# Inverse deviations by square root and VectorE reciprocal, an earlier gate product and another order of halves

**Profile.** One profiled execution on the slowest core, in us unless ns is written; L12 is line 12 of the kernel. 1 busy time (PEld: TensorE's weight loads), 2 busy tenths in 40 slices (PEclk: granted clock), 3 DMA queues, 4 the chain that ended last, 5 costly groups with the idle time before them and its releaser, 6 DMA issues.

```text
span 1637.6 us, 23706 instructions
## 1 busy us (share of the span) xinstructions
PE 1560.2 (95%) x8965; PEld 1358.1 (83%) x8965; DVE 1295.6 (79%) x1301; ACT 1061.2 (65%) x971; POOL 100.2 (6%) x155
## 2 busy tenths in 40 slices
PE   7899997999999999999999999999999999999991
PEld 7789997999999997887887887887887887887881
DVE  5786544678546778889889889889889889889887
ACT  4983323766325455777777777777777777777772
POOL 3105100011000011000000000000000000002001
PEclk9999999999999999999999999999999999999996
DMA  9747703689555537999999999999999999999991
GB/s 274 224 129 238 264 2 118 194 270 305 189 177 183 178 130 286 382 366 363 381 365 361 381 365 360 383 365 359 383 364 361 381 363 363 377 367 363 393 360 66
DMA packets 228402, 480.27 MB, mean 293 GB/s; under 512 B 9756, under 2 KB 69164, under 8 KB 228041
## 3 DMA queue, kind: packets, MB, share of 16 engines
q1 hardware_dynamic: 217000, 439.33, 74.9%
q0 software_dynamic: 11344, 40.12, 7.5%
HBM read 452.88 MB, written 26.77 MB: 293 GB/s over the span
## 4 chain that ended last, share of the span: by engine, by line
PE 87%; ACT 6%; DVE 4%; issue 1%; DMA 1%; DVEq 0%; SPq 0%; ACTq 0%; POOLq 0%
PE bank L1995 13%; PE bank L1994 13%; PE bank L1998 13%; PE bank L2023 12%; PE bank L379 6%; PE bank L390 6%; PE bank L380 6%; PE bank L2029 6%; ACT high L341 2%; DVE low L346 1%; PE bank L1724 1%; PE bank L1745 1%; PE bank L2006 1%; PE bank L1877 1%; PE bank L1878 1%
## 5 line engine op out<-in xcount | busy, mean ns | idle before, releaser
L346 DVE TENSOR_TENSOR low<-raw,high 128x2048 fp32r<-128x2048 f32 x408 | 931.1, 2291 | 184.2 <-ACT high L341 183.8
L341 ACT ACTIVATE high<-raw 128x2048 fp32r<-128x2048 f32 x408 | 780.0, 1917 | 320.1 <-PE bank L1998 101.6
L1994 PE MATMUL bank<-high,xgh 128*128 128x512 f32 x896 | 358.8, 400 | 0.7 <-DVE xgl L1520 0.7
L1995 PE MATMUL bank<-high,xgl 128*128 128x512 f32 x896 | 355.2, 396 | 0.0
L1998 PE MATMUL bank<-low,xgh 128*128 128x512 f32 x896 | 245.7, 396 | 0.0
L379 PE MATMUL bank<-xhb,high 128*128 128x266 f32 (+1 forms) x832 | 222.5, 299 | 10.3 <-ACT xhb L823 7.6
L380 PE MATMUL bank<-xlb,high 128*128 128x266 f32 (+1 forms) x832 | 215.7, 290 | 0.0
L1998 PEld LDWEIGHTS bank<-low,xgh 128*128 128x128 f32 x896 | 168.9, 188 | 41.1
L1994 PEld LDWEIGHTS bank<-high,xgh 128*128 128x128 f32 x896 | 168.6, 188 | 39.1 <-issue 0.9
L1995 PEld LDWEIGHTS bank<-high,xgl 128*128 128x128 f32 x896 | 168.7, 188 | 38.7
L379 PEld LDWEIGHTS bank<-xhb,high 128*128 128x128 f32 x832 | 162.1, 195 | 12.5 <-issue 9.4
(11 more groups left out here) (390 smaller groups left out, 1527.0 us busy)
## 6 DMA issues: line engine op xcount, KB each, us to landing
raw<-in_moe_w_gu_dram SPq DMA_DIRECT2D x224, 1024.0 KB, 5.3
raw<-in_moe_w_down_dram SPq DMA_DIRECT2D x115, 1024.0 KB, 5.7
raw<-in_ffn_w_gu_dram SPq DMA_DIRECT2D x22, 1024.0 KB, 6.2
raw<-in_gdn_w_in_dram SPq DMA_DIRECT2D x16, 1024.0 KB, 10.1
tok<-zeros POOLq DMA_DIRECT2D x26, 512.0 KB, 18.1
raw<-in_sc_w_in_dram SPq DMA_DIRECT2D x12, 1024.0 KB, 5.1
raw<-in_ffn_w_down_dram SPq DMA_DIRECT2D x11, 1024.0 KB, 5.0
tok<-ysb SPq DMA_DIRECT2D x9, 512.0 KB, 5.6
```

The source lines that it names most:

```text
L341: eng.activation(high[:, n % SPLIT, :], raw[:, n % RAW, :], ACT.Copy).then_inc(high_ready, 1)
L346: eng.tensor_tensor(low[:, n % RAW, :], raw[:, n % RAW, :], high[:, n % SPLIT, :].bitcast(F32), ALU.subtract).then_inc(low_ready, 1)
L1994: pe.matmul(out, xgh[:, 4 * kh + k, :], wh[:, k, :], start=kh + k == 0, stop=False)
L1995: pe.matmul(out, xgl[:, 4 * kh + k, :], wh[:, k, :], start=False, stop=False)
```

**Starting point.**

| what | value |
|---|---|
| median of 3 runs | 1637.24 us (1634.95 to 1639.14) |
| the profiled execution's own time | 1639.28 us |
| its span in the profile | 1637.6 us |
| TensorE busy | 1560.2 us (95%) |
| VectorE busy | 1295.6 us (79%) |
| ScalarE busy | 1061.2 us (65%) |
| chain that ended last | PE 87%, ACT 6%, DVE 4% |

**Reference program.**

```python
# output norm of the gated DeltaNet mixer, per head of 128
o = o * lax.rsqrt(jnp.mean(jnp.square(o), axis=-1, keepdims=True) + NORM_EPS) * norm_w.astype(f32)
o = o * jax.nn.silu(z.astype(f32)).reshape(bsz, t, GDN_HEADS, GDN_DV)
y = o.reshape(bsz, t, GDN_V_W).astype(x.dtype) @ w_out
...
# after each mixer and each feed-forward, four times in all
hp = layer_norm(ALPHA * hp + mp, ln_g[i, 0], ln_b[i, 0])    # (x - mean) * rsqrt(var + eps) * g + b
```

**Modification.** All norms replace `Ln` and `Exp(-0.5 x)` on ScalarE by `Sqrt` on ScalarE and a reciprocal on VectorE, with another table set preloaded. In the output norm, VectorE multiplies the output by the gate as soon as the squares are taken, and the root's reciprocal afterwards. In the second chunk the low halves of earlier columns follow its scaling. The first output block goes through `first_slot`, which takes all products with high halves of the activations first, and those with their low halves last. Cut to its core:

```diff
-            act.activation(osqs[:, :, :], bank[2][:, 0:64].rearrange("p (h b) -> p h b", h=8), ACT.Ln, scale=1.0 / 128,
-                           bias=eps[:, 0:1]).then_inc(osq_log, 1)
-            act.wait_ge(osq_log, 1)
-            act.activation(osqs[:, :, :], osqs[:, :, :], ACT.Exp, scale=-0.5).then_inc(osq_inv, 1)
+            act.activation(osqs[:, :, :], bank[2][:, 0:64].rearrange("p (h b) -> p h b", h=8), ACT.Sqrt, scale=1.0 / 128,
+                           bias=eps[:, 0:1]).then_inc(osq_root, 1)
...
-            def out_inverse(c):
+            def out_root(c):
                 for g in range(2):
                     act.wait_ge(osq_psum, 2 * c + g + 2)
-                    act.activation(T[:, c, 4 * g:4 * g + 4, :], heads(6 + g), ACT.Ln, scale=1.0 / 128,
-                                   bias=eps[:, 0:1]).then_inc(osq_log, 1)
-                for g in range(2):
-                    act.wait_ge(osq_log, 2 * c + g + 2)
-                    act.activation(T[:, c, 4 * g:4 * g + 4, :], T[:, c, 4 * g:4 * g + 4, :], ACT.Exp, scale=-0.5).then_inc(osq_inv, 1)
+                    act.activation(T[:, c, 4 * g:4 * g + 4, :], heads(6 + g), ACT.Sqrt, scale=1.0 / 128,
+                                   bias=eps[:, 0:1]).then_inc(osq_root, 1)
...
             def norm_scale(l):
-                act.preload_act_table_set("natural_log")
+                act.preload_act_table_set("sqrt_and_others")
                 act.wait_ge(var_psum, l + 1)
-                act.activation(rvar[:, :], bank[5][:, 0:N], ACT.Ln, scale=1.0 / D, bias=eps[:, 1:2]).then_inc(var_inv, 1)
-                act.wait_ge(var_inv, l + 1)
-                act.activation(rstd[:, 0:N], rvar[:, :], ACT.Exp, scale=-0.5).then_inc(var_root, 1)
+                act.activation(rvar[:, :], bank[5][:, 0:N], ACT.Sqrt, scale=1.0 / D, bias=eps[:, 1:2]).then_inc(var_root, 1)
...
-            def out_scaled(c, g, i):
+            def out_gated(c, g):
                 hs, cs = slice(4 * g, 4 * g + 4), slice(CH * c, CH * c + CH)
-                dve.wait_ge(osq_inv, 2 * c + g + 2)
-                step(dve.tensor_tensor(T[:, c, hs, :], T[:, c, hs, :], zgate[:, hs, cs], ALU.mult))
+                dve.wait_ge(osq_ready, 2 * c + g + 2)
+                step(dve.tensor_tensor(qkv[:, 16 + 4 * g:20 + 4 * g, cs], heads(4 - 2 * c + g), zgate[:, hs, cs], ALU.mult))
+
+            def out_scaled(c, g):
+                hs, cs = slice(4 * g, 4 * g + 4), slice(CH * c, CH * c + CH)
+                dve.wait_ge(osq_root, 2 * c + g + 2)
+                step(dve.reciprocal(T[:, c, hs, :], T[:, c, hs, :]))
                 step.wait()
-                dve.tensor_tensor(qkv[:, 16 + 4 * g:20 + 4 * g, cs], heads(4 - 2 * c + g), T[:, c, hs, :], ALU.mult).then_inc(on_ready, 1)
+                v = qkv[:, 16 + 4 * g:20 + 4 * g, cs]
+                dve.tensor_tensor(v, v, T[:, c, hs, :], ALU.mult).then_inc(on_ready, 1)
...
             for g in range(2):
-                out_scaled(0, g, g)
+                out_gated(0, g)
+            for g in range(2):
+                out_scaled(0, g)
             dve.wait_ge(o_psum, 4)
             step(dve.tensor_tensor(S[:, :, :], S[:, :, :], egl[:, :].rearrange("p (h o) -> p h o", o=1)
                                    .to_broadcast([128, 8, 128]), ALU.mult))
...
             dve.wait_ge(vn_psum, 4)
             for g in range(2):
+                out_gated(1, g)
+            for g in range(2):
+                out_scaled(1, g)
+            for g in range(2):
                 out_low(1 + g, slice(4 * g, 4 * g + 4), slice(NP, N))
             for g in range(2):
                 out_low(3 + g, slice(4 * g, 4 * g + 4), slice(0, CH))
-            for g in range(2):
-                out_scaled(1, g, 2 + g)
             for p in range(4):
                 out_low(5 + p, slice(2 * p, 2 * p + 2), slice(CH, NP))
...
+            def deviation(l):
+                dve.wait_ge(var_root, l + 1)
+                step(dve.reciprocal(rstd[:, 0:N], rvar[:, :]))
+                step.wait()
...
             dve.wait_ge(rstd_ready, 1)
+            step(dve.reciprocal(rstd_n[:, :], rstd_n[:, :]))
+            step.wait()
...
-                dense_slot(pe, n, 2 * (n % 2), xh, xl, out_arrives if n == OUT0 else None,
+                if n == OUT0:
+                    first_slot(pe, n, 0, xh, xl, lambda k: pe.wait_ge(xh_ready, 8 + 4 + k // 2 + 1),
+                               lambda k: pe.wait_ge(xl_ready, 8 + 4 + k // 2 + 1))
+                    continue
+                dense_slot(pe, n, 2 * (n % 2), xh, xl,
                            half=(lambda: mean_sums(0, 0, 6)) if n == GU0 - 1 else None)
```

More of the change, by code:

```diff
@@ L278, in hybrid_step @@
             sem("vn_psum"), sem("vn_ready"), sem("s_psum"), sem("s_ready"), sem("ks_psum"), sem("r_ready"), sem("o_psum"))
-        osq_ready, osq_psum, osq_log, osq_inv, on_ready = (
-            sem("osq_ready"), sem("osq_psum"), sem("osq_log"), sem("osq_inv"), sem("on_ready"))
+        osq_ready, osq_psum, osq_root, on_ready = (
+            sem("osq_ready"), sem("osq_psum"), sem("osq_root"), sem("on_ready"))
         down_psum, tap_ready = sem("down_psum"), sem("tap_ready")
         gate_scaled, c_scaled = sem("gate_scaled"), sem("c_scaled")
-        res_ready, mean_psum, xc_ready, lnsq_ready, var_psum, var_inv, var_root, scaled, x_new = (
-            sem("res_ready"), sem("mean_psum"), sem("xc_ready"), sem("lnsq_ready"), sem("var_psum"), sem("var_inv"),
+        res_ready, mean_psum, xc_ready, lnsq_ready, var_psum, var_root, scaled, x_new = (
+            sem("res_ready"), sem("mean_psum"), sem("xc_ready"), sem("lnsq_ready"), sem("var_psum"),
             sem("var_root"), sem("scaled"), sem("x_new"))
@@ L302, in hybrid_step @@
         b_in = [sem(f"b_in{i}") for i in range(3)]
-        vec_in, var_ready, log_ready, rstd_ready, y_ready, y_out = (
-            sem("vec_in"), sem("var_ready"), sem("log_ready"), sem("rstd_ready"), sem("y_ready"), sem("y_out"))
+        vec_in, var_ready, rstd_ready, y_ready, y_out = (
+            sem("vec_in"), sem("var_ready"), sem("rstd_ready"), sem("y_ready"), sem("y_out"))
         def cols(w, at, n=256):
@@ L347, in split_low, with first_slot @@
                               ALU.subtract).then_inc(low_ready, 1)
-        def first_slot(pe, n, b, l):
+        def first_slot(pe, n, b, hi, lo, arrive_h, arrive_l):
             wh = high[:, n % SPLIT, :].rearrange("p (k f) -> p k f", k=KT)
@@ L354, in first_slot @@
             pe.wait_ge(low_ready, n + 1)
+            width = hi.shape[2]
             for k in range(KT):
-                pe.wait_ge(xh_ready, halves_base(l) + k + 2)
+                arrive_h(k)
                 for t in range(2):
                     f = slice(128 * t, 128 * t + 128)
-                    pe.matmul(bank[b + t][:, 0:WIDE], wh[:, k, f], xhb[:, k, :], start=k == 0, stop=False)
-                    pe.matmul(bank[b + t][:, 0:WIDE], wl[:, k, f], xhb[:, k, :], start=False, stop=False)
+                    pe.matmul(bank[b + t][:, 0:width], wh[:, k, f], hi[:, k, :], start=k == 0, stop=False)
+                    pe.matmul(bank[b + t][:, 0:width], wl[:, k, f], hi[:, k, :], start=False, stop=False)
             for k in range(KT):
-                pe.wait_ge(xl_ready, halves_base(l) + k + 2)
+                arrive_l(k)
                 for t in range(2):
                     f = slice(128 * t, 128 * t + 128)
-                    last = pe.matmul(bank[b + t][:, 0:WIDE], wh[:, k, f], xlb[:, k, :], start=False, stop=k == KT - 1)
+                    last = pe.matmul(bank[b + t][:, 0:width], wh[:, k, f], lo[:, k, :], start=False, stop=k == KT - 1)
             last.then_inc(slot_used, 1)
@@ L827, in _ @@
             values(1)
-            out_inverse(0)
+            out_root(0)
             out_squares(1)
@@ L833, in _ @@
                 out_high(2 + g, slice(4 * g, 4 * g + 4), slice(0, CH))
-            out_inverse(1)
+            out_root(1)
             for p in range(4):
@@ L940, in _ @@
                     norm_shift(1, k)
-            act.preload_act_table_set("natural_log")
+            act.preload_act_table_set("sqrt_and_others")
             act.wait_ge(var_ready, 1)
-            act.activation(rstd_n[:, :], moments[:, :, 1], ACT.Ln, bias=eps[:, 1:2]).then_inc(log_ready, 1)
-            act.wait_ge(log_ready, 1)
-            act.activation(rstd_n[:, :], rstd_n[:, :], ACT.Exp, scale=-0.5).then_inc(rstd_ready, 1)
+            act.activation(rstd_n[:, :], moments[:, :, 1], ACT.Sqrt, bias=eps[:, 1:2]).then_inc(rstd_ready, 1)
             act.wait_ge(nmr_ready, 1)
@@ L987, in _ @@
                         split_high(act, MOE0 + i + SPLIT, done, rounds)
-            act.preload_act_table_set("natural_log")
+            act.preload_act_table_set("sqrt_and_others")
             act.wait_ge(var_ready, 2)
-            act.activation(rstd_n[:, :], moments[:, :, 1], ACT.Ln, bias=eps[:, 1:2]).then_inc(log_ready, 1)
-            act.wait_ge(log_ready, 2)
```

(28 more changed lines are left out.)

**Estimate beforehand.** The prediction took TensorE to bound the kernel as a whole, waiting ahead of the first output block on ScalarE and VectorE. Its terms, +4 - 1 = about +3 us, gave 1640 us, range 1629 to 1645.

**Effect.** The edit hardly moved the run time (+0.19%).

| what | before | after |
|---|---|---|
| median of 11 runs | 1637.48 us (1634.95 to 1639.98) | 1640.64 us (1638.59 to 1643.09) |
| ratio to before, 95% interval | 1 | 1.0019 (1.0011 to 1.0027) |
| span of the profiled execution | 1637.6 us | 1639.7 us |
| DVE busy | 1295.6 us | 1313.0 us |
| ACT busy | 1061.2 us | 1047.9 us |

The kernel became slower by 0.19%, about 3 us (1.8 to 4.4 us by the interval). VectorE gained 17.4 us of work and ScalarE lost 13.3.

The account below looks back on a forecast made before the run.

Parts of the forecast that it names:

- VectorE's line of reciprocals ahead of the first output block: Output norm: VectorE runs four long reciprocals in order, state update between the pairs; last product at about 260.3 us, against 253.5.
- +4 us for the output block: First output block behind the output norm: its end comes some 4 us later, the new order of halves taken in.
- -1 us for the routing norm: Norm ahead of the experts: has a 128x3 reciprocal and saves up to 1 us.
- The reciprocal's price: VectorE's reciprocal in the norms: about 6 ns an element, estimated 3.6 us for 128x512 and 1.9 us for 128x264.
- The layer norms: about nothing: Layer norms: lose 1.28 us of table load and 0.43 of exponential, gain 1.9 of reciprocal, about nothing in sum.
- The last norm's root: Last norm of the kernel: hidden behind VectorE's products, no term in the sum.
- The other side: Reciprocal costs 0.7 us: waits shrink 5 to 6 us there, 1 to 2 elsewhere; about 1629.5 us; faster by over 0.3%: 0.26.

**Why the prediction was right, and which terms were off.**

**The main cause.** The kernel became slower (ratio 1.0019, about 3 us) because the four reciprocals of 128x512 in the output norm take 3.35 us each on VectorE, three of them in line ahead of the first output block and the fourth ahead of its second half. With a product of 0.69 us in their place and all else as changed (a kernel that leaves out these reciprocals and so computes other values), the kernel took 1630.53 us, 0.50% below the kernel before (ratio 0.9950, 0.9936 to 0.9963). With the output norm alone back at logarithm and exponential it took 1637.20 us, 0.14% below it. So the earlier gate product, the later low halves and the new order of products gain together, and the reciprocals take more than they give. With the old order of products put back alone the kernel took 1647.26 us (ratio 1.0050), so the new order is worth about 5 us in it. What the earlier gate and the later low halves bring each by itself was not measured.

**The time.** 1640 us was forecast, 1640.64 measured; the forecast rise was 3 us, the measured one 3.2 (1.8 to 4.4). The mechanism that was named, VectorE's line of reciprocals ahead of the first output block, is the one that the runs show. That the total came so close is in part luck: its two terms, +4 us for the output block and -1 us for the routing norm, were both too large, and their errors have opposite signs.

**The reciprocal's price.** The prediction drew 3.6 us for 128x512 and 1.9 for 128x264 out of an excess of some 17 ns in a row of three elements. Measured: 3.35 and 1.80. That it came out so near is luck in part. The excess was at the limit of what such rows tell: 0.18 us is a rounded figure, the row took 176 ns, and the excess is 13 ns, a quarter less; the last norm's reciprocal of the same size took 168. Added to the product's 0.69 us, as 17 ns give 3.6 us for 128x512, 13 would have given an estimate of 2.9 us and the 5 ns of the other row 1.5. The sizes now measured settle it: 6.2 ns an element. The Trainium skill ("VectorE: DVE Perf Modes", section "First, the fixed hardware budget") says that the reciprocal is an iterative divide with a repeat count of 8; at the 0.96 GHz of the same page of the Trainium skill (section "Specifications") an estimate of eight cycles would be 8.3 ns an element. The trace agrees that it is far dearer than a product, by 4.8 times at 128x512, but its 6.2 ns is nearer to six such cycles, and the measurement decides.

**The output block: the term that was mis-sized.** Four us later were forecast for the block's end. The stage, counted from the transpose that ends the triangular inverse to the first residual behind the block, grew by 2.30 us (35.80 to 38.10). Three things lie in the difference. The four reciprocals are a quarter of a microsecond shorter each than supposed. The sample columns' norm lost a table load and an exponential ahead of the state's first use, which brought the state's first copy from 4.86 to 4.23 us behind the transpose; the prediction left that chain out. And the block itself took 9.00 us instead of 7.62. About 1.0 us of that is the clock, which stayed at 1.2 GHz until 258.83 us, 5.8 us into the block and over 24 products (before: until 257.18, 3.2 us and 14 products); about 0.4 us is a second wait inside the block, for the high halves behind the fourth reciprocal. The prediction names no term for the clock. The first two made the forecast too high, the last too low.

**The layer norms: about nothing.** Right. With logarithm and exponential put back in the layer norms alone, the kernel took 1641.42 us (ratio 1.0016, against 1.0019). From the first of these roots' start to the first use of the inverse deviation it takes 2.35 us now (296.02 to 298.37) and 2.25 before (295.58 to 297.83). TensorE's only wait in the 40 us behind it is 2.28 us for other work, in both.

**The routing norm: up to 1 us.** Too much. The first use of its inverse deviation did come 1.29 us earlier (4.03 us behind the start of TensorE's router sums before, 2.74 after), but TensorE did not wait for it: its sums and transposes run on without a gap for 11.8 us before and 11.7 after, and the logits now wait for those sums (0.73 us). From the start of the sums to the first expert matmul it took 24.16 us before (601.26 to 625.42) and 24.04 after (603.23 to 627.27). The table load that this norm lost came back at 610.26 us, ahead of ScalarE's activation of the gates. The last norm's root is hidden behind VectorE's three products, as forecast; its reciprocal stands behind them on VectorE, and the step from those products' start to the next took 3.79 us instead of 3.71.

**The other side.** A reciprocal as cheap as a product was priced at about 1629.5 us. The run with products in the output norm, its layer norms left as changed, took 1630.53. Its output stage was 7.5 us shorter than in the kernel before (35.80 to 28.33), where 5 to 6 us had been put down: the block started 6.0 us earlier, and behind a wait of only 2.19 us the clock stayed full, which brought 1.5 more.

**What stays open.** The output stage explains 2.3 of the 3.2 us; the rest lies within the interval. A fall of the clock behind the second layer norm cost 1.5 us in the one trace of the kernel after (7.52 us from that block's first matmul to the variance sums, against 5.99). It came in one of three traces of the kernel before too, and whether the change makes it more frequent was not settled.

**What to carry to other kernels.**

Moving a function from ScalarE to VectorE moves it into another engine's line: price it there at its full size, and see what stands before and behind it. A table load took 1.28 us here ahead of tiles of 3 to 512 elements alike, a reciprocal grows by 6.2 ns with each element along the free axis. In each chunk of the output norm two loads and a pair of exponentials (2 x 1.28 + 1.15 us for two tiles) were exchanged for 6.7 us of reciprocals and lost, while for 264 elements the exchange was even, and for three it gained 0.1 us because TensorE had not waited for that norm. A change of several parts can hide good ones: the early gate, the late low halves and the new order of products, taken together, are worth keeping without the long reciprocals.

**What the runs showed of the hardware.**

- VectorE's reciprocal: 168 to 176 ns for 3 elements a partition, 555 for 64, 1802 for 264, 3345 for 512; a product of 512 takes 692.
- The cost of a wait on TensorE is more than its length. Behind waits of 4.96 us and more ahead of the output block the granted clock was 0.50 for 3 to 6 us; behind one of 2.19 us it stayed at 1.00, and the same block took 6.16 us instead of 7.6 to 9.0. The length of the wait alone does not tell: ahead of a later block a wait of 2.28 us, in the kernel before and after, was followed by a fall (granted clock 0.88 from 316 to 330 us in both traces).
- The fall is not the same in every execution: behind one and the same wait of 2.59 us at the second layer norm, the kernel before kept its clock in two traces and lost it in one.
- A table load took 1.28 us and the exponential began 10 ns behind it (245.94 + 1.28 to 247.23, with logarithm and exponential put back in the output norm). The Trainium skill ("ScalarE: Activation LUTs", section "What ACT_TABLE_LOAD costs") gives about 1283 ns, with which these traces agree, and another 1380 for a drain at each switch, which they do not show; the measurement decides.
